# The weight sums and x sums of the seven-product feed-forward stages, formed on VectorE instead of GpSimd

### Which function is being tuned?

```python
def swiglu(xn, w_in, w_out):
    a, b = jnp.split(xn @ w_in, 2, axis=-1)
    return (jax.nn.silu(a) * b) @ w_out
...
    for layer in range(DEPTH):
...
        x = x + 0.5 * swiglu(rmsnorm(x, ffn_norm[layer, 0]), ffn_w_in[layer, 0], ffn_w_out[layer, 0])
...
        x = x + mix
        x = x + 0.5 * swiglu(rmsnorm(x, ffn_norm[layer, 1]), ffn_w_in[layer, 1], ffn_w_out[layer, 1])
```

### What was edited?

The sums leave GpSimd's list. `weight_sum` puts each of the four weight sums of pair j+1 into VectorE's list for pair j, at four places; for the first pair of a run they stand together, in the first half right after the plain pair 0, in the second half within the last output block. The four sums of x stand together on VectorE behind the plain pair 1. Operands and results are the same as before.

```diff
--- before.py
+++ after.py
@@ -791,6 +791,22 @@
                 act.wait_ge(w_used, o0)
             act.activation(split_weights(p)[0], full_weights(p, j), ACT.Copy).then_inc(p_high, 1)
 
+        def weight_sum(dve, run, p, j):
+
+            w = pair_weights(j)
+            if p == 7:
+                dve.wait_ge(pair_a[j % 2], run.landed(j))
+                dve.wait_ge(pair_b[j % 2], run.landed(j))
+            else:
+                dve.wait_ge(w_summed, run.summed({5: 7, 6: 5, 3: 6}[p], j))
+            if p != 5:
+                past(dve, p_low, run.made(p, j - 1) if j else 7 * run.first)
+            out, a, b, op = {7: (w_sum[:, 0, :], w[:, 0, W1], w[:, 1, W1], ALU.subtract),
+                             5: (w[:, 1, W1], w[:, 1, W1], w[:, 1, W2], ALU.add),
+                             6: (w_sum[:, 1, :], w[:, 1, W1], w[:, 0, W1], ALU.subtract),
+                             3: (w_sum[:, 2, :], w[:, 0, W2], w_sum[:, 1, :], ALU.subtract)}[p]
+            dve.tensor_tensor(out, a, b, op).then_inc(w_summed, 1)
+
         def piece_low(dve, run, p, j):
             dve.wait_ge(p_high, run.made(p, j))
             hi, lo = split_weights(p)
@@ -886,19 +902,24 @@
                 if j:
                     up_first(j - 1)
                 if more:
-                    piece_low(dve, run, 1, j + 1)
+                    weight_sum(dve, run, 7, j + 1)
                 if j:
                     product(j - 1)
+                if more:
+                    piece_low(dve, run, 1, j + 1)
+                    weight_sum(dve, run, 5, j + 1)
                 piece_low(dve, run, 3, j)
                 piece_low(dve, run, 4, j)
                 if j:
                     low(j - 1)
                 if more:
+                    weight_sum(dve, run, 6, j + 1)
                     gate_first(j)
                     piece_low(dve, run, 7, j + 1)
                     gate_scaled(j)
                     up_second(j)
                     piece_low(dve, run, 6, j + 1)
+                    weight_sum(dve, run, 3, j + 1)
                     piece_low(dve, run, 2, j + 1)
                     gate_second(j)
                     piece_low(dve, run, 5, j + 1)
@@ -965,6 +986,8 @@
                             split_low(dve, o0 + 2 + 2 * i + k, k, UA)
                         if more == 3 and k == 0:
                             nxt = RUNS[s, 1]
+                            for p in (7, 5, 6, 3):
+                                weight_sum(dve, nxt, p, 0)
                             piece_low(dve, nxt, 1, 0)
                             piece_low(dve, nxt, 7, 0)
                             piece_low(dve, nxt, 6, 0)
@@ -979,7 +1002,11 @@
                     run = RUNS[s, h]
                     if h == 0:
                         pair(0, UA)
+                        for p in (7, 5, 6, 3):
+                            weight_sum(dve, run, p, 0)
                         pair(1, UA)
+                        for p in (7, 5, 6, 4):
+                            x_sum(dve, run, p)
                         sum_low(dve, run, 7)
                         sum_low(dve, run, 5)
                         piece_low(dve, run, 1, 0)
@@ -1002,45 +1029,16 @@
 
             return FH * (2 * int(s[3]) + h)
 
-        def ffn_pool(pool, s, m):
-
-            def sums(run, j):
-                w = pair_weights(j)
-                pool.wait_ge(pair_a[j % 2], run.landed(j))
-                pool.wait_ge(pair_b[j % 2], run.landed(j))
-
-                def spare(p):
-                    past(pool, p_low, run.made(p, j - 1) if j else 7 * run.first)
-
-                def after(p):
-                    pool.wait_ge(w_summed, run.summed(p, j))
-
-                spare(7)
-                pool.tensor_tensor(w_sum[:, 0, :], w[:, 0, W1], w[:, 1, W1], ALU.subtract).then_inc(w_summed, 1)
-                after(7)
-                pool.tensor_tensor(w[:, 1, W1], w[:, 1, W1], w[:, 1, W2], ALU.add).then_inc(w_summed, 1)
-                spare(6)
-                after(5)
-                pool.tensor_tensor(w_sum[:, 1, :], w[:, 1, W1], w[:, 0, W1], ALU.subtract).then_inc(w_summed, 1)
-                spare(3)
-                after(6)
-                pool.tensor_tensor(w_sum[:, 2, :], w[:, 0, W2], w_sum[:, 1, :], ALU.subtract).then_inc(w_summed, 1)
-
-            run = RUNS[s, 0]
-            sums(run, 0)
-            pool.wait_ge(y_ready, KT * (run.norm + 1))
+        def x_sum(eng, run, p):
+
             y = [[yf[:, ks, ts] for ts in (T1, T2)] for ks in (K1, K2)]
-            done = 4 * run.norm
-            pool.tensor_tensor(tf[:, 0], y[1][1], y[0][1], ALU.subtract).then_inc(t_full, 1)
-            pool.tensor_tensor(tf[:, 1], y[0][1], y[0][0], ALU.subtract).then_inc(t_full, 1)
-            pool.wait_ge(t_full, done + 2)
-            pool.tensor_tensor(tf[:, 2], y[1][1], tf[:, 1], ALU.subtract).then_inc(t_full, 1)
-            pool.wait_ge(t_full, done + 3)
-            pool.tensor_tensor(tf[:, 3], y[1][0], tf[:, 2], ALU.subtract).then_inc(t_full, 1)
-            for j in range(1, run.n):
-                sums(run, j)
-            for j in range(RUNS[s, 1].n):
-                sums(RUNS[s, 1], j)
+            i = (7, 5, 6, 4).index(p)
+            if i == 0:
+                eng.wait_ge(y_ready, KT * (run.norm + 1))
+            if i > 1:
+                eng.wait_ge(t_full, 4 * run.norm + i)
+            a, b = ((y[1][1], y[0][1]), (y[0][1], y[0][0]), (y[1][1], tf[:, 1]), (y[1][0], tf[:, 2]))[i]
+            eng.tensor_tensor(tf[:, i], a, b, ALU.subtract).then_inc(t_full, 1)
 
         def wide_d(t):
 
@@ -2754,8 +2752,6 @@
             for counted in (h_ready, b_s, b_o, b_v2, b_t2, b_t2v, b_t2a):
                 pool.nop(nofuse=True).then_inc(counted, 1)
             for s in STAGES:
-                if (s, 0) in RUNS:
-                    ffn_pool(pool, s, NORMS[s])
                 if s == "ret":
                     ret_pool(pool, cg)
                 if s == "kv":
```

### What did one profiled run look like?

One profiled execution on the slowest core, in us unless ns is written; L12 is line 12 of the kernel. 1 busy time (PEld: TensorE's weight loads), 2 busy tenths in 40 slices (PEclk: granted clock), 3 DMA queues, 4 the chain that ended last, 5 costly groups with the idle time before them and its releaser, 6 DMA issues.

```text
span 2986.7 us, 51831 instructions
## 1 busy us (share of the span) xinstructions
PE 2781.1 (93%) x20531; PEld 2548.4 (85%) x20531; DVE 1685.5 (56%) x2447; ACT 992.8 (33%) x1713; POOL 594.7 (20%) x538
## 2 busy tenths in 40 slices
PE   6999999999999899999999999999978867999999
PEld 6999998787878689999978899999955546999999
DVE  6848743536353687486532433344568844585783
ACT  4525432222213244253313211223235522452451
POOL 3504303212121053251001000000010022251440
PEclk9999999999999899999999999999979989999999
DMA  3232232334242322222326122222140054222222
GB/s 114 79 106 78 89 109 71 135 105 153 87 163 71 120 82 87 87 92 83 111 78 231 57 90 80 78 95 77 57 155 1 1 171 155 84 79 99 78 84 90
DMA packets 83175, 288.32 MB, mean 97 GB/s; under 512 B 10464, under 2 KB 18720, under 8 KB 82352
## 3 DMA queue, kind: packets, MB, share of 16 engines
q1 hardware_dynamic: 64224, 212.37, 21.4%
q0 software_dynamic: 18768, 73.42, 7.0%
HBM read 260.97 MB, written 33.16 MB: 98 GB/s over the span
## 4 chain that ended last, share of the span: by engine, by line
PE 40%; DVE 15%; issue 5%; ACT 2%; DMA 1%; POOL 1%; POOLq 1%; ACTq 0%; DVEq 0%; SPq 0%
PE ps L560 29%; DVE w_low L797 4%; DVE hl_s L881 2%; DVE att_stats L2191 1%; PE ps L670 1%; PE ps L1701 1%; PE ps L672 1%; PE ps L674 1%; DVE probs L2203 1%; PE ps L1725 1%; PE ps L2093 1%; DMA cmp_pages<-in_pages_cmp 1%; DVE probs_T L2213 1%; DVE h_full_s L877 1%; ACT w_high L792 1%
## 5 line engine op out<-in xcount | busy, mean ns | idle before, releaser
L443 DVE TENSOR_TENSOR w_low<-w_staged,w_high 128x1024 fp32r<-128x1024 f32 (+1 forms) x220 | 313.0, 1423 | 421.4 <-ACT w_high L438 410.8
L438 ACT ACTIVATE w_high<-w_staged 128x1024 fp32r<-128x1024 f32 (+1 forms) x220 | 252.4, 1148 | 780.5 <-PE ps L560 642.9
L670 PE MATMUL ps<-xh_s,w_high 128*128 128x288 f32 x912 | 274.3, 301 | 25.3 <-DVE x_normed L861 14.6
L672 PE MATMUL ps<-xl_s,w_high 128*128 128x288 f32 x912 | 270.5, 297 | 0.0
L674 PE MATMUL ps<-xh_s,w_low 128*128 128x288 f32 x912 | 269.9, 296 | 0.0
L560 PE MATMUL ps<-hh_s,w_high 128*128 128x288 f32 x1056 | 225.8, 295 | 4.2 <-DVE w_low L443 4.2
L560 PE MATMUL ps<-hl_s,w_high 128*128 128x288 f32 x1056 | 225.3, 294 | 0.0
L560 PE MATMUL ps<-hh_s,w_low 128*128 128x288 f32 x1056 | 224.5, 294 | 0.0
L672 PE MATMUL ps<-t_low,w_high 128*128 128x288 f32 x684 | 202.4, 296 | 0.0
L670 PE MATMUL ps<-t_high,w_high 128*128 128x288 f32 x684 | 202.1, 295 | 0.2 <-DVE w_low L797 0.2
L674 PE MATMUL ps<-t_high,w_low 128*128 128x288 f32 x684 | 202.0, 295 | 0.0
(11 more groups left out here) (442 smaller groups left out, 6781.9 us busy)
## 6 DMA issues: line engine op xcount, KB each, us to landing
w_staged<-in_wa SPq DMA_DIRECT2D x210, 512.0 KB, 3.5
w_staged<-in_wb SPq DMA_DIRECT2D x64, 704.0 KB, 4.0
w_next_pair<-in_wa SPq DMA_DIRECT2D x60, 512.0 KB, 3.6
sample_state<-in_state POOLq DMA_DIRECT2D x32, 512.0 KB, 7.1
out_state_s<-sample_state POOLq DMA_DIRECT2D x32, 512.0 KB, 4.7
cmp_pages<-in_pages_cmp POOLq DMA_DIRECT2D x36, 256.0 KB, 4.9
cmp_pages<-in_pages_cmp SPq DMA_DIRECT2D x28, 256.0 KB, 4.7
k_pages<-in_pages_k SPq DMA_DIRECT2D x32, 128.0 KB, 3.4
```

Source lines behind the costliest of these rows:

```text
L438: act.activation(wh[:, slot, 0:size], wf[:, slot, 0:size], ACT.Copy).then_inc(hi_ready, 1)
L443: dve.tensor_tensor(wl[:, slot, 0:size], wf[:, slot, 0:size], wh[:, slot, 0:size].bitcast(F32), ALU.subtract).then_inc(lo_ready, 1)
L670: pe.matmul(ps[:, product_bank(p, j), 0:HALF], w_hi[:, cols], x_hi[:, k, :], start=(p in (1, 7, 2) and k == 0), stop=False, skip_group_che ...
L672: pe.matmul(ps[:, product_bank(p, j), 0:HALF], w_hi[:, cols], x_lo[:, k, :], start=False, stop=False, skip_group_check=True)
```

### What were the times without the change?

| | before |
|---|---|
| time, median of 3 runs | 2985.18 us (2984.66 to 2989.54) |
| the profiled execution: time | 2988.4 us |
| its span in the trace | 2986.7 us |
| TensorE matmul (PE) busy | 2781.1 us, 93% |
| VectorE (DVE) busy | 1685.5 us, 56% |
| ScalarE (ACT) busy | 992.8 us, 33% |
| GpSimd (POOL) busy | 594.7 us, 20% |

### What was predicted before the run?

The prediction took VectorE's loop, not TensorE, to set the pace of a pair (11.78 us). From 2985 us it took 14 for the wait at L861 and 1 for the starts of runs: 2970 us, range 2961 to 2984.

### What happened to the run time?

The kernel now needs 1.2% less time.

The kernel after the change took 2954.74 us (median of 4 runs, 2939.89 to 2956.15) against 2985.62 us before in the same series: a ratio of 0.9883, 95% interval 0.985 to 0.9916, some 31 us faster. The forecast was 2970 us, and 2961 to 2984 for the range: the side was right, the size about half.

The account below looks back on a forecast made before the run.

Parts of the forecast that it names:

- Contention as the reason for the long operations: Seven-product pairs: three VectorE operations ran long beside GpSimd sums; removal refunds 3.0 us a pair, added sums cost 2.4 us.
- The margin of 0.3 us: Seven-product pairs: VectorE's loop at 11.2 us would stay below TensorE's 11.5 us; called thin in the prediction.
- TensorE alone would need about 11.5 us (11.78 less 14.6 / 57 pairs): Seven-product pairs: TensorE's own time per pair, from the 11.78 us pair less its 14.6 us wait over 57 pairs.
- the sum had 14: Seven-product pairs: TensorE's wait for VectorE's join at L861 goes, a gain of about 14 us.
- The start of a run: Starts of runs: some 10 us gained by faster sums of x, 3 us lost in each of three stages; net +1 us.
- TensorE's gap ahead of the first product: Start of each first half: faster sums of x shorten the rest of TensorE's 25.3 us idle time, some 10 us.
- VectorE's wait for pair 0's weights: Middle of the plain pairs: VectorE waits about 6.7 us for weights, delaying TensorE 3 us in each of three stages.
- The rival of a much slower kernel: Long operations not due to GpSimd; VectorE's loop grows 2.4 us in 57 pairs, about 3115 us; slower overall given 0.09.
- the slow handover: Experiments' rival: the path from loaded weights over GpSimd's slow sums to the low parts set the pace; no chance given.

### Why the forecast had the right side and half the size

**The main cause.** GpSimd's elementwise sums held up VectorE, and VectorE's loop set the pace of the seven-product pairs. The kernel fell from 2985.6 to 2954.7 us. Before the change, in the pairs that ran slow, three VectorE operations of each began while a GpSimd sum ran and took 1.5 to 1.85 us in place of 0.68 to 0.75. The change ends this; the four sums that it adds to a pair, 0.60 us each, are 2.4 us where the collisions were 3.0, so VectorE is busy 1663.5 us where it was 1685.5, and a pair falls from 11.78 to 11.15 us, TensorE's own pace. Within the runs of pairs that is 25.5 us of the 32.2 by which the two traces differ. Useless GpSimd subtractions on tiles of the old size (128x512) beside the new kernel brought 13.54 us a pair and 3069.6 us in all; with GpSimd's weight sums cut to 8 columns in the old kernel its pairs took 11.15 us and the kernel 2960.4.

**Contention as the reason for the long operations: right.** The forecast was that 3.0 us a pair would be refunded to VectorE and 2.4 added, which makes its loop 11.2 us. The three operations fell back to 0.69, 0.75 and 0.68 us, and VectorE kept pace with 11.15 us a pair. It has nothing to spare at that: in a pair it is idle only for 1.27 us behind ScalarE. The margin of 0.3 us that was counted on is not there, as TensorE's pace is as short as VectorE's. The Trainium skill, "GPSIMD Engine Reference", section "Key points", says that GpSimd shares its SBUF interfaces with VectorE and contends with VectorE instructions that have two SBUF inputs or are in a 2-port performance mode. The traces agree on the first: operations with two inputs in SBUF grew, the joins that read PSUM stayed at 0.44 to 0.45 us beside a running GpSimd. One operation with a single SBUF input grew too, the cast of 128x576 (2.63 us in place of 0.46 in one stage); in which mode it ran no trace shows.

**What failed: "TensorE alone would need about 11.5 us (11.78 less 14.6 / 57 pairs)".** This step took TensorE's own pace from its idle time ahead of the product matmuls behind VectorE's join of product 7, 14.6 us, spread over all 57 pairs. TensorE's own pace is 11.15 us, and the runs gave 25.5 us where the sum had 14: that is some 11.5 us of the 16 by which the forecast gain of 15 us fell short of the measured 31. Most of the rest lies in the start of the runs, below. Two things were wrong in this step. The 14.6 us came in 38 waits, not in all 57 pairs: at the start of a second half TensorE still had lead to lose, and ran two or three pairs in 11.15 us. That alone makes 0.38 us a slow pair, where 11.78 - 11.15 = 0.63 was lost. And the row shows less idle time than a wait costs: a matmul is shown 0.30 us long, its end being modelled, while the next one can start 0.133 us after it. The weight loads of the same matmuls show the loss better. In one run of 11 pairs before the change (2784 to 2911 us), which lost 127.24 - 122.52 = 4.72 us against the same run after it, the waits of TensorE (engine and line, releaser, us in total, times, longest) are by its matmuls

```profile
PE ps L670 <- DVE x_normed L861: 2.8, 7, 0.4
```

and by its weight loads

```profile
PEld ps L670 <- issue: 4.5, 8, 0.6
```

The page of before had this too. Its weight-load row of line 670 is

```profile
L670 PEld LDWEIGHTS ps<-xh_s,w_high 128*128 128x128 f32 x912 | 172.4, 189 | 34.3 <-issue 34.2
```

and after the change it is

```profile
L670 PEld LDWEIGHTS ps<-xh_s,w_high 128*128 128x128 f32 x912 | 171.2, 188 | 2.6 <-DVE w_low L813 2.5
```

The difference is 31.7 us; that of the matmul rows is 25.3 less 1.9, or 23.4. The starts of the same matmuls give 36.1 us for these stretches (25.5 within the runs and 10.6 in the gaps ahead of them), so the loads come nearer, but they too show less than the whole. The Trainium skill, "Perfetto Trace Analysis", section "Identifying the Most-Contended Engine", warns that matmul busy time is a poor measure of how close a kernel is to roofline, because pipelined matmuls look smaller in the trace, and names the busy time of the weight loads as one of the better ones. In this case the loads were the better one: in that run before the change the matmuls were busy 124.11 of 127 us, the loads 122.47, and the same work took 122.52 us after the change.

**The start of a run: taken as +1 us, measured +5.5.** The forecast set a gain against a loss here. TensorE's gap ahead of the first product was to shrink by some 10 us, as the sums of x get faster: it gave 10.6, in two stages, and in the trace of before it follows VectorE operations that those sums stretched from 4.5 to 14.1 us. VectorE's wait for pair 0's weights was put at 6.7 us, and TensorE's loss at 3 us in each of three stages: VectorE waited 6.9, and TensorE lost 3.9 and 4.2 us in two; the first stage gained 3.0 us up to its first product instead of losing 3. There TensorE already waited 3.9 us before the change in the plain pairs, behind VectorE operations that GpSimd had stretched (a cast of 128x576 took 2.63 us there, 0.46 after the change); now it waits 1.8 us. With only the sums of x put back on GpSimd the new kernel took 2964.7 us: there they ran beside VectorE's weight sums, and TensorE's wait among the plain pairs was 9.1 us in the last stage where it is 3.5.

**The rival of a much slower kernel** (the long VectorE operations are not long because of GpSimd, nothing is refunded, 2.4 us more in each of 57 pairs) did not come: the three operations became short. Its price was put at about 3115 us; 57 times 2.4 us on top of 2985 makes 3122.

What stays open: some runs of either kernel are 15 to 20 us shorter than the rest (2939.9 after; 2965.8 and 2968.4 before). No trace caught one, and the medians do not hang on them. Not shown either is a kernel with the slow handover and no collisions; that the handover cost nothing rests on the missing wait in VectorE's pair before the change.

### What carries over to other kernels?

Before work is moved off or onto GpSimd, look for VectorE operations of one form with two durations: where the long ones overlap GpSimd's, VectorE pays for GpSimd's work, and moving it can be free (here 2.4 us of sums in place of 3.0 us of collisions in a pair). Read what a TensorE wait costs from the period of a repeated piece, or else from the weight loads, and take TensorE's own pace from a stretch where it waits for nothing (here the first pairs of a second half, 11.15 us), not from the idle time of the matmul rows. An in-order engine that takes over work also takes over its waits: each first stretch should be looked at for a load that has not landed.

### What was not expected of the hardware?

A VectorE operation with its operands in SBUF that begins while a GpSimd elementwise operation runs is not slowed in proportion but held until that one is done. In the kernel before, all 98 low parts of 128x512 that began so ended 0.55 us after GpSimd's operation (0.546 to 0.555); beside the useless subtractions it was all 153 (0.543 to 0.549), whether GpSimd's operation took 1.04 or 1.49 us. Larger ones in the kernel before ended later by their size, 0.61 to 0.62 us after for 128x576 (48 times) and 1.21 to 1.22 for 128x1152 (8 times): each its own undisturbed length (0.68, 0.75, 1.35) less 0.13 to 0.14 us. So almost the whole of the held operation is still to be done when GpSimd's ends.

It works the other way too. A low part already running when GpSimd's operation began kept its 0.67 to 0.69 us (94 times before, 108 beside the useless subtractions), and GpSimd's was held in its place: the useless subtraction took 1.04 us with no such operation running at its start (54 times), and 1.30 to 1.55 with one (174 times), and then it ended 0.90 us after VectorE's. Operations of VectorE that read PSUM neither held nor were held: 49 of 128x288 that began beside a GpSimd sum in the kernel before took 0.44 to 0.45 us.
